# A longer filling before the first transposes, and sampled biases by DMA, in a hybrid decoder layer on one core

## The chip, the cores and the metric

One NeuronCore of one Trainium2 chip runs the whole layer as one program. The metric is device time in microseconds; before the change three runs took 1344.4 to 1345.21 us, median 1344.5 us.

## The reference

The reference is one layer of a decoder for 256 prompt tokens and 8 sampled sequences of 4 new tokens each (32 sampled tokens, 288 in all), model width 2048, in float32:

```
u = rms_norm(x, norm_mix) @ w_in          # q,f,i,g of 8 HGRN2 heads; q,k,v of 16/4 attention heads
a = HGRN2(...)                            # gated linear recurrence with a state per head
b = sliding-window attention(...)         # window 128, QK norm, position bias, one sink per head
x = x + concat([a, b]) @ w_out
x = x + (silu(h @ w_gate) * (h @ w_up)) @ w_down,   h = rms_norm(x, norm_ffn)
```

The attention adds a bias that depends on the head and on the distance between query and key (`rel_bias_table` in 32 distance buckets), and the softmax has one extra logit for each head, the sink. For the sampled tokens the keys are 128 cached ones and the 4 new ones, so a sampled query at place l of its four sees 132 biases, and its row needs the bias row of its head, shifted by l, and the sink of its head.

## The kernel before

All activations stand transposed, features on the 128 partitions and the 288 tokens along the free axis. A weight slab of 1 MB is loaded by the queue of SP into `raw`; ScalarE (ACT) rounds it to the fp32r type (`wh`, helper `high`), VectorE (DVE) keeps the rest (`wl`, helper `low`), and each tile of the product is three passes on TensorE (PE): high weights by high and by low activations (L1721, L1722), then low weights by high activations (L1725), each a product of 128x128 weights with 288 columns. The order of the work on each engine is written out by hand; the engines meet by semaphores. From slab 4 on PE runs through the steps `s` of one loop, and at a step's start or in the middle of its passes (`between`) come the small products of the attention and of the recurrence.

The start is different. SP loads x in four quarters of 512 features and between them the first four pieces of `w_in`. PE first runs `warm(10)`: ten products of `ones`, 128 columns in plain float32 (each of which is two passes), which wait only for a GpSimd (POOL) memset of `ones`. Then PE transposes the 16 rows of the norm's gain (L1686), runs `warm(5)`, waits for the gain's copy on DVE (L1079), transposes the sampled tokens (`xs_transposes`, L1612) and the first four tiles of x (`x_transpose`, L1606), and runs `warm(3)`. DVE scales and splits the sampled tokens (L1083 to L1086), ACT writes the high part of each x tile (L709) and DVE the low part (L1092); then `first_part(0)` to `first_part(3)` are the products of the four quarters (L1639, L1643, L1648), with the transposes of the next quarter between them. Counters such as `gain_done`, `xs_done`, `ssq_zero`, `xs_split` release each of these steps.

```
warm(10)
...transpose of the gain...
warm(5)
pe.wait_ge(gain_done, 1)
xs_transposes()
for k in range(4):
    x_transpose(k)
warm(3)
```

The biases come at the steps s = 4 and 5. At s = 4 one product (L1702) makes `by_dist`, for each head the bias by distance; DVE copies it (L1138). At s = 5 `bias_of_rows` (L1706 to L1711) makes the 132 biases and the sink of every sampled row by eight products with the selector `rows_of`, and DVE copies them to `s_bias` and `head_g[:, 3:4]` (L1142, L1143). POOL stores `by_dist` to the DRAM line `bias_line` (L547), spreads it to `bias_rows` (L549) and loads from there the biases of the prompt (`load_bias`, L558). The sampled biases are first read at step 23 (`s_bias_place`). The sampled attention's last product, `sampled_out` (L1864 to L1872), goes through the eight sequences: four products of 128 rows with the cached values, then four of 32 rows with the new values, added to the same places of one bank.

Of the kernel before, what the change touches and what calls it, by code (L numbers as in the profile page):

```python
# [22 lines left out]
F32 = mybir.dt.float32  # L23
# [57 lines left out]
F_ONES, F_TABLE, F_ROWS, F_OWN, F_ONES2 = 1, 2, 4, 6, 7  # L81
# [13 lines left out]
def constants():  # L95

    ident = np.eye(P, dtype=np.float32)

    pair_win = np.zeros((P, 64), np.float32)
    pair_win[np.arange(P), 32 + np.arange(P) // HD] = 1  # L100

    whole_win = np.zeros((P, 64), np.float32)
    whole_win[:, 32:34] = 1
    own = np.zeros((P, NB), np.float32)
    own[np.arange(P), np.arange(P) % TS // LB] = 1
    of_token = np.zeros((P, TS), np.float32)
# [12 lines left out]

    rows_of = np.zeros((BH, LB, P), np.float32)  # L120
    for h in range(BH):
        for l in range(LB):
            rows_of[h, l, 32 * (h // G) + LB * (h % G) + l] = 1
    return small, masks, bucket_of, rows_of.reshape(BH, -1)


def layer_kernel(nc, x_prompt, x_sample, cache_k, cache_v, state_hgrn, norm_mix, w_in, lower_bounds, hgrn_norm,
                 q_norm, k_norm, attn_sinks, rel_bias_table, w_out, norm_ffn, w_gate, w_up, w_down,
                 c_small, c_masks, c_bucket, c_rows,
# [11 lines left out]
    with ExitStack() as ctx:  # L141
# [23 lines left out]
        head_g = sb("head_g", [P, 4])  # L165
# [54 lines left out]
        rows_of = reg_a[0:BH, 384:896]  # L220
        table = reg_a[0:33, 896:912]
        by_dist = reg_a[0:BH, 912:1296]
        sink_col = reg_a[0:BH, 1296:1297]
# [35 lines left out]
        xs_done = sem("xs_done")  # L259
# [5 lines left out]
        params_t = sem("params_t")  # L265
        params_done = sem("params_done")
# [15 lines left out]
        gain_t = sem("gain_t")  # L282
        gain_done = sem("gain_done")
        z_made = sem("z_made")
        is_made = sem("is_made")
        ssq_zero = sem("ssq_zero")
        ssq_done = sem("ssq_done")
        diag_made = sem("diag_made")
        rms_spread = sem("rms_spread")
# [19 lines left out]
        line_out = sem("line_out")  # L309
        bias_in = [sem("bias_in0"), sem("bias_in1")]  # L310
# [208 lines left out]
        def _(pool):  # L519
            nc.gpsimd.memset(ones, 1.0).then_inc(filled, 1)  # L520
            for loaded in x_in:
                pool.wait_ge(loaded, 16)
            pool.dma_start(bucket_of, c_bucket).then_inc(early_in, 16)
            pool.dma_start(rows_of, c_rows).then_inc(early_in, 16)
            pool.dma_start(table[0:N_BUCKETS, :], rel_bias_table).then_inc(early_in, 16)
            with nc.allow_non_contiguous_dma(reason="sixteen sinks"):
                pool.dma_start(sink_col, attn_sinks.rearrange("o h -> h o")).then_inc(early_in, 16)
# [8 lines left out]
            pool.wait_ge(xs_split, 3)  # L536
# [11 lines left out]
            pool.wait_ge(line_out, 16)  # L548
            pool.dma_start(bias_rows, bass.AP(bias_line.tensor, 0, [[384, BH], [0, P], [1, 384]])).then_inc(line_out, 16)  # L549
# [115 lines left out]
        def _(act):  # L665
# [27 lines left out]
            def x_squares(quarter):  # L693
                act.wait_ge(ssq_zero, 2)
                act.wait_ge(x_in[quarter], 16)
                act.wait_ge(x_sample_in, 16)
                if quarter:
                    act.wait_ge(ssq_done, 2 * quarter + 1)
                for j in range(2 if quarter else NTT):
                    nc.scalar.activation(reg_g[:, 2 * j:2 * j + 2, 0:256],  # L700
                                         xtok[:, j, 512 * quarter:512 * quarter + 512]
                                         .rearrange("p (a c) -> p a c", a=2),
                                         ACT.Square, accum_out=rs_parts[:, j, quarter:quarter + 1]).then_inc(ssq_done, 1)

            def x_tile(k):
                if k == 0:
                    act.wait_ge(gain_done, 1)
# [208 lines left out]
            act.wait_ge(ssq_zero, 1)  # L916
# [137 lines left out]
        def _(dve):  # L1054
# [20 lines left out]
            def norm1():  # L1075
                nc.vector.memset(rs, 0.0).then_inc(ssq_zero, 1)
                nc.vector.memset(rs_parts[:, :, :], 0.0).then_inc(ssq_zero, 1)
                dve.wait_ge(gain_t, 1)
                nc.vector.tensor_copy(gains[:, 0, :], mx[:, 3, 0:KD]).then_inc(gain_done, 1)  # L1079
                dve.wait_ge(gain_done, 1)  # L1080
                dve.wait_ge(xs_done, 1)
# [6 lines left out]
                for k in range(KD):  # L1088
                    if k % 2 == 0:
                        dve.wait_ge(xt_copied_a, k // 2 + 1)  # L1090
                    dve.wait_ge(acth_done, k + 1)
                    nc.vector.scalar_tensor_tensor(out=act_l[:, k, 0:TP], in0=x_slot[k % 4],  # L1092
                                                   scalar=gains[:, 0, k:k + 1], in1=act_h[:, k, 0:TP].bitcast(F32), op0=ALU.mult, op1=ALU.subtract)\
                        .then_inc(actl_done, 1)
                    if k % 2:
                        nc.vector.tensor_copy(xT[:, k, 0:TP], x_slot[k % 4]).then_inc(xt_copied_v, 1)
                    if k == 1:
                        nc.vector.tensor_copy(xT[:, :, TP:T].rearrange("p (g i) t -> p g i t", g=4), xs_turned)\
                            .then_inc(xs_split, 1)
# [13 lines left out]
                dve.wait_ge(params_t, 1)  # L1113
                nc.vector.tensor_copy(gains[:, 1, :], mx[:, 0, R_FFN:R_LB])
                nc.vector.tensor_copy(lbs[:, 0, :], mx[:, 0, R_LB:R_Q])
                nc.vector.tensor_copy(head_g[:, 0:3], mx[:, 0, R_Q:N_ROWS]).then_inc(params_done, 1)
                dve.wait_ge(part_done, 3)
                low(4, None)
                dve.wait_ge(rms_spread, 1)
# [20 lines left out]
            def bias_of_rows():  # L1140
                dve.wait_ge(lut_done, 2)
                nc.vector.tensor_copy(s_bias, mx[:, 2, 0:132])  # L1142
                nc.vector.tensor_copy(head_g[:, 3:4], mx[:, 2, 132:133]).then_inc(lut_copied, 1)  # L1143

# [89 lines left out]
            def s_bias_place():  # L1234
                dve.wait_ge(filled, F_ROWS)
                for b in range(NB):
# [26 lines left out]
            def s_softmax_front():  # L1263
                dve.wait_ge(ss_biased, 3)
                link(nc.vector.tensor_reduce(s_st[:, 0, :], s_scores, AX.X, ALU.max))
                link(nc.vector.tensor_scalar(s_st[:, 0, :], s_st[:, 0, :], head_g[:, 3:4], None, ALU.max))
                nc.vector.tensor_scalar(s_st[:, 1, :], s_st[:, 0, :], -1.0, None, ALU.mult)
                nc.vector.tensor_scalar(s_st[:, 2, :], s_st[:, 0, :], -1.0, head_g[:, 3:4], ALU.mult, ALU.add)\
# [178 lines left out]
            for s in range(4, S_FFN):  # L1447
# [21 lines left out]
                if s == S_LUT + 1:  # L1469
                    bias_of_rows()  # L1470
# [122 lines left out]
        def _(pe):  # L1593
# [15 lines left out]
            def xs_transposes():  # L1609
# [3 lines left out]
                ins.then_inc(xs_done, 1)  # L1613

            def params_transpose():
# [3 lines left out]
                nc.tensor.transpose(mx[:, 0, 0:N_ROWS], param_rows, ident[0:N_ROWS, 0:N_ROWS]).then_inc(params_t, 1)  # L1619

            def spread_rms():
# [6 lines left out]
                ins.then_inc(rms_spread, 1)  # L1628

            def first_part(quarter):  # L1630
# [25 lines left out]
                for n in range(4):  # L1656
                    if quarter == 0 and n == 2:
                        pe.wait_ge(high_done, 1)
                        pe.wait_ge(xs_split, 3)
# [18 lines left out]
            pe.wait_ge(filled, F_ONES)  # L1678
# [9 lines left out]
            pe.wait_ge(gain_done, 1)  # L1688
# [9 lines left out]
            def bias_by_distance():  # L1698
                pe.wait_ge(early_in, 64)
# [3 lines left out]

            def bias_of_rows():
# [4 lines left out]
                for l in range(LB):  # L1709
# [37 lines left out]
            def qk_squares(b):  # L1747
                tiles = range(4 * b, min(4 * b + 4, 10))
                pe.wait_ge(qk_sq, tiles[-1] + 1)
                pe.wait_ge(params_done, 1)  # L1750
# [109 lines left out]
            def sampled_out():  # L1860
# [4 lines left out]
                for b in range(NB):  # L1865
                    for k in range(KVH):
                        mm(out[32 * k:32 * k + 32, b], s_probs_t[:, b, 32 * k:32 * k + 32],
                           v_cache[:, b, HD * k:HD * k + HD], start=True, stop=False)
                    for k in range(KVH):
                        ins = mm(out[32 * k:32 * k + 32, b], s_new_t[:, b, 32 * k:32 * k + 32],  # L1870
                                 v_tok[0:TS, 2, HD * k:HD * k + HD], start=False, stop=True)
# [193 lines left out]
            def at_start(s):  # L2065
                if s == S_LUT:
                    bias_by_distance()
                if s == S_LUT + 1:
                    bias_of_rows()
# [270 lines left out]
```

## Time and profile before

| | us |
|---|---|
| median of three runs | 1344.5 (1344.4 to 1345.21) |
| the profiled execution | 1345.76 |
| its span, first to last instruction | 1344.0 |
| PE busy | 1336.3 (99%) |
| DVE busy | 777.1 (58%) |
| ACT busy | 531.6 (40%) |
| POOL busy | 114.2 (8%) |

The granted TensorE clock was 0.998 of full speed on the mean of the span. The chain of work that ended last is 98% PE. DMA moved 231.43 MB, 172 GB/s on the mean. A row of the timeline gives the start, the time until the group's last instruction ends, engine, line, operation, output <- inputs and count; one row can hold several instructions of one line. Matmuls overlap: a product of 288 columns shows as 0.29 us though the next one starts much sooner, so rates are read from starts.

### The profile page before, as it was taken

How to read it: one execution, taken by the hardware profiler on the slowest of the kernel's cores; microseconds unless marked ns; L12 is line 12 of the kernel's file. 1: busy time of each engine (PE TensorE's matmuls, PEld its weight loads, DVE VectorE, ACT ScalarE, POOL GpSimd, SP SyncE). 2: the span in 40 equal slices, each digit the busy share in tenths (PEclk: the TensorE clock that was granted, in tenths of full speed). 3: DMA queues.
4: the chain of work that ended last, by engine and by line, in shares of the span. 5: the costliest groups of instructions: out<-in, count | busy, mean ns of one | idle time of the engine just before them, and what ended most of it. 6: DMA issues, size and time to landing. Idle time of an engine off the chain costs nothing.

```text
span 1344.0 us, 25308 instructions
## 1 busy us (share of the span) xinstructions
PE 1336.3 (99%) x11069; PEld 1306.4 (97%) x11069; DVE 777.1 (58%) x1025; ACT 531.6 (40%) x631; POOL 114.2 (8%) x153
## 2 busy tenths in 40 slices
PE   9999999999999999999999999999999999999999
PEld 9999999888999999999999999999999999999998
DVE  5556766799538475555464545545554555546455
ACT  6448975323343353333333333333323333333332
POOL 1111420223100530000000000000000000000000
PEclk9999999999999999999999999999999999999999
DMA  8995554657744556555555655556555555655552
GB/s 271 291 297 136 151 162 120 180 145 219 248 137 157 166 149 184 161 163 162 175 160 157 177 165 160 157 169 172 162 161 162 178 158 161 164 175 160 157 176 84
DMA packets 316244, 231.43 MB, mean 172 GB/s; under 512 B 5074, under 2 KB 285851, under 8 KB 315846
## 3 DMA queue, kind: packets, MB, share of 16 engines
q1 hardware_dynamic: 309516, 205.82, 53.2%
q0 software_dynamic: 6112, 23.59, 5.6%
q8 instruction: 87, 1.43, 0.4%
q10 hardware_dynamic: 506, 0.42, 0.1%
q14 instruction: 23, 0.19, 0.0%
HBM read 220.01 MB, written 14.97 MB: 175 GB/s over the span
## 4 chain that ended last, share of the span: by engine, by line
PE 98%; DVE 1%; ACT 1%; issue 0%; POOL 0%; ACTq 0%; DVEq 0%; POOLq 0%
PE acc L1721 30%; PE acc L1725 30%; PE acc L1722 29%; PE mx L1911 1%; PE mx L1823 0%; PE acc L1643 0%; PE mx L1795 0%; PE acc L1639 0%; PE acc L1681 0%; PE mx L2002 0%; PE mx L1810 0%; PE mx L1975 0%; DVE wl L1067 0%; PE acc L1648 0%; PE mx L2037 0%; PE mx L1606 0%
## 5 line engine op out<-in xcount | busy, mean ns | idle before, releaser
L1721 PE MATMUL acc<-act_h,wh 128*128 128x288 f32 x2160 | 584.1, 299 | 0.0
L1722 PE MATMUL acc<-act_l,wh 128*128 128x288 f32 x2160 | 580.7, 295 | 0.0
L678 ACT ACTIVATE wh<-raw 128x2048 fp32r<-128x2048 f32 x191 | 364.7, 1910 | 237.4 <-PE acc L1725 234.1
L1067 DVE TENSOR_TENSOR wl<-raw,wh 128x2048 fp32r<-128x2048 f32 x192 | 440.1, 2292 | 5.2 <-ACT wh L678 5.1
L1721 PEld LDWEIGHTS acc<-act_h,wh 128*128 128x128 f32 x2160 | 406.5, 188 | 5.9 <-issue 5.0
L1722 PEld LDWEIGHTS acc<-act_l,wh 128*128 128x128 f32 x2160 | 405.4, 188 | 0.1
L1725 PE MATMUL acc<-act_h,wl 128*128 128x288 f32 x2160 | 313.5, 297 | 0.0
L1725 PEld LDWEIGHTS acc<-act_h,wl 128*128 128x128 f32 x2160 | 293.9, 188 | 4.9 <-issue 4.0
L1721 PE MATMUL acc<-mix_h,wh 128*128 128x288 f32 x832 | 228.3, 299 | 0.0
L1722 PE MATMUL acc<-mix_l,wh 128*128 128x288 f32 x832 | 227.8, 295 | 0.0
L1721 PEld LDWEIGHTS acc<-mix_h,wh 128*128 128x128 f32 x832 | 157.1, 189 | 1.7 <-issue 1.7
L1722 PEld LDWEIGHTS acc<-mix_l,wh 128*128 128x128 f32 x832 | 156.1, 188 | 0.0
L1725 PE MATMUL acc<-mix_h,wl 128*128 128x288 f32 x832 | 142.3, 296 | 0.0
L1583 DVE TENSOR_TENSOR reg_x<-acc,reg_x 128x288 f32<-128x288 f32 x164 | 73.8, 455 | 94.5 <-PE acc L1725 94.5
L1725 PEld LDWEIGHTS acc<-mix_h,wl 128*128 128x128 f32 x832 | 120.2, 188 | 0.0
L1539 DVE TENSOR_TENSOR reg_t<-acc,reg_t 128x288 f32<-128x288 f32 x44 | 20.2, 458 | 125.9 <-PE acc L1725 125.8
L1016 ACT ACTIVATE reg_t<-reg_t 128x288 f32<-128x288 f32 x44 | 19.6, 446 | 185.3 <-DVE reg_t L1539 185.3
L1019 ACT ACTIVATE mix_h<-reg_t 128x288 fp32r<-128x288 f32 x44 | 19.6, 446 | 179.1 <-DVE reg_t L1547 179.1
L1547 DVE TENSOR_TENSOR reg_t<-acc,reg_t 128x288 f32<-128x288 f32 x44 | 20.1, 458 | 119.1 <-PE acc L1725 119.1
L1432 DVE TENSOR_TENSOR reg_x<-acc,reg_x 128x288 f32<-128x288 f32 x32 | 14.3, 452 | 37.5 <-PE acc L1725 37.5
L1541 DVE TENSOR_TENSOR reg_t<-reg_t 128x288 f32<-128x288 f32 x44 | 20.2, 458 | 22.6 <-ACT reg_t L1016 22.6
L1551 DVE TENSOR_TENSOR mix_l<-reg_t,mix_h 128x288 fp32r<-128x288 f32 x44 | 20.2, 458 | 22.6 <-ACT mix_h L1019 22.6
(295 smaller groups left out, 779.6 us busy)
## 6 DMA issues: line engine op xcount, KB each, us to landing
raw<-in_w_gate_dram SPq DMA_DIRECT2D x44, 1024.0 KB, 5.6
raw<-in_w_up_dram SPq DMA_DIRECT2D x44, 1024.0 KB, 5.6
raw<-in_w_down_dram SPq DMA_DIRECT2D x44, 1024.0 KB, 5.1
raw<-in_w_in_dram SPq DMA_DIRECT2D x43, 1024.0 KB, 6.1
raw<-in_w_out_dram SPq DMA_DIRECT2D x16, 1024.0 KB, 5.5
reg_x<-in_state_hgrn_dram POOLq DMA_DIRECT2D x16, 256.0 KB, 5.1
out_dram<-reg_x POOLq DMA_DIRECT2D x16, 256.0 KB, 3.7
bias_rows<-bias_line POOLq DMA_DIRECT2D x1, 3072.0 KB, 16.9
```

The lines of the kernel that those rows point to most:

```text
L678: nc.scalar.activation(wh[:, s % WH, :], raw[:, s % RAW, :], ACT.Copy).then_inc(high_done, 1)
L1016: nc.scalar.activation(tmp[:, 2 + t % 2, :], tmp[:, t % 2, :], ACT.Silu).then_inc(gate_silu, 1)
L1019: nc.scalar.activation(mix_h[:, FC * (c % 2) + t, :], tmp[:, 4 + t % 2, :], ACT.Copy)\
L1067: nc.vector.tensor_tensor(wl[:, s % WL, :], raw[:, s % RAW, :], wh[:, s % WH, :].bitcast(F32), ALU.subtract).then_inc(low_done, 1)
L1539: nc.vector.tensor_tensor(tmp[:, t % 2, :], ps, rstd2, ALU.mult).then_inc(gate_scaled, 1)
L1541: nc.vector.tensor_tensor(tmp[:, 2 + t % 2, :], tmp[:, 2 + t % 2, :], rstd2, ALU.mult)\
L1547: nc.vector.tensor_tensor(tmp[:, 4 + t % 2, :], ps, tmp[:, 2 + t % 2, :], ALU.mult)\
L1551: nc.vector.tensor_tensor(mix_l[:, slot, :], tmp[:, 4 + t % 2, :], mix_h[:, slot, :].bitcast(F32), ALU.subtract)\
L1583: nc.vector.tensor_tensor(xT[:, m, :], acc[n][:, 0:T], xT[:, m, :], ALU.add)\
L1721: mm(out, w_h[:, i, cols], a_hi[:, place(i), :], start=(i == 0), stop=False)
L1722: mm(out, w_h[:, i, cols], a_lo[:, place(i), :], start=False, stop=False)
L1725: ins = mm(out, w_l[:, i, cols], a_hi[:, place(i), :], start=False, stop=(i == k - 1))
```

## The change

- The filling is new. DVE first sets the whole of `mix_h` (8 x 288 elements on each partition) to ones, and PE waits for that. 16 products of 288 columns in fp32r, with 128 of these ones as weights, stand where `warm(10)` stood; the gain's transpose follows; then 4 and 45 more, the 45 in groups of three that read their 288 ones in different orders (two-dimensional strides, offsets of 4 and 8 elements) or write them in one. Only after these 49 come the transposes of the sampled tokens. `warm(3)` stays.
- `bias_of_rows` goes: its eight products on PE, its two copies on DVE and the loads of `rows_of` and of `sink_col`. In their place POOL sets `s_bias` and a new tile `s_sink` to zero, and loads the sinks by four DMAs and, from `bias_line`, the biases by four DMAs, ahead of the spread to `bias_rows`. `s_bias_place` waits for the eight.
- `sampled_out` runs the 32 products with the cached values first and the 32 with the new ones after them.
- Counters are merged: `turned` stands for the four transposes and spreads of PE, `norm_set` for six steps of DVE.

```
-            warm(10)
+            pe.wait_ge(norm_set, N_WIDE)
+            warm_wide(16, (1, 288))
             pe.wait_ge(small_in, 16)
             pe.wait_ge(gain_in, 16)
-            nc.tensor.transpose(mx[:, 3, 0:KD], param_rows[0:KD], ident[0:KD, 0:KD]).then_inc(gain_t, 1)
-            warm(5)
-            pe.wait_ge(gain_done, 1)
+            nc.tensor.transpose(mx[:, 3, 0:KD], param_rows[0:KD], ident[0:KD, 0:KD]).then_inc(turned, 1)
+            warm_wide(4, (1, 288))
+            warm_wide(3, (4, 36), (144, 2), (1, 4))
+            warm_wide(3, (4, 36), (512, 2), (1, 4))
...
+            warm_wide(3, (16, 9), (512, 2), (1, 16))
+            warm_wide(3, (4, 36), (512, 2), (1, 4), out=((4, 36), (144, 2), (1, 4)))
+            warm_wide(3, (1, 288), at=4)
+            warm_wide(3, (1, 288), at=8)
+            warm_wide(3, (1, 288))
+            pe.wait_ge(filled, F_ONES)
+            pe.wait_ge(norm_set, N_GAIN)
             xs_transposes()
...
+            def warm_wide(n, *dims, at=0, out=((1, 288),)):
+                for _ in range(n):
+                    mm(pattern(acc[3][:, 0:512], 0, *out), wide[:, 0:P], pattern(wide, at, *dims), start=True, stop=True)
...
             def norm1():
-                nc.vector.memset(rs, 0.0).then_inc(ssq_zero, 1)
+                nc.vector.memset(mix_h[:, :, :].bitcast(F32), 1.0).then_inc(norm_set, 1)
+                nc.vector.memset(rs, 0.0).then_inc(norm_set, 1)
...
-            def bias_of_rows():
-                pe.wait_ge(lut_copied, 1)
-                for l in range(LB):
-                    mm(mx[:, 2, 0:132], rows_of[:, P * l:P * l + P], by_dist[:, 127 - l:127 - l + 132],
-                       start=(l == 0), stop=(l == LB - 1))
-                for l in range(LB):
-                    ins = mm(mx[:, 2, 132:133], rows_of[:, P * l:P * l + P], sink_col,
-                             start=(l == 0), stop=(l == LB - 1))
-                ins.then_inc(lut_done, 1)
...
+            for k in range(KVH):
+                pool.dma_start(s_bias[32 * k:32 * k + G * LB, :],
+                               bass.AP(bias_line.tensor, 384 * G * k + WIN - 1, [[384, G], [-1, LB], [1, WIN + LB]]))\
+                    .then_inc(rows_in, 16)
...
                 for b in range(NB):
                     for k in range(KVH):
                         mm(out[32 * k:32 * k + 32, b], s_probs_t[:, b, 32 * k:32 * k + 32],
-                           v_cache[:, b, HD * k:HD * k + HD], start=True, stop=False)
+                           v_cache[:, b, HD * k:HD * k + HD], start=(b == 0), stop=False)
+                for b in range(NB):
                     for k in range(KVH):
```

## Rows read from the trace of the kernel before

**Rows 1.** Busy time by stretch: length, then each engine's, granted clock, DMA.

```profile
8.10:11.50 3.40, 1.71 (x12) 1.31 (x11) 3.37 (x8) 3.40 (x8) 0.00 (x0) 1.00 1.07 391
11.50:15.00 3.50, 3.50 (x16) 3.44 (x17) 3.50 (x6) 2.83 (x9) 0.00 (x0) 0.51 1.05 386
...
44.00:240.00 196.00, 195.83 (x1622) 184.07 (x1624) 117.29 (x187) 125.59 (x224) 38.98 (x57) 1.00 0.67 189
```

**Rows 2.** Who PE waited for in all: total us, times, longest.

```profile
PE mx L1702 <- DVE rstd L1121: 1.1, 1, 1.1
```

**Rows 3.** Timeline of PE from the start to the first products.

```profile
1.01 4.25 PE L1681 MATMUL acc<-reg_a 128*128 128x128 f32 x20 [1.01 <-POOL reg_a L520]
...
5.35 1.38 PE L1681 MATMUL acc<-reg_a 128*128 128x128 f32 x10
6.57 0.60 PE L1612 MATMUL acc<-small,reg_qkf 128*128 128x128 f32 x4
...
7.88 0.83 PE L1681 MATMUL acc<-reg_a 128*128 128x128 f32 x6
9.64 0.37 PE L1639 MATMUL acc<-act_h,wh 128*128 128x288 f32 x1 [0.94 <-DVE act_l L1086]
...
11.32 0.44 PE L1643 MATMUL acc<-act_l,wh 128*128 128x288 f32 x1 [0.76 <-DVE act_l L1092]
```

**Rows 4.** Busy time of L1681 alone: length, PE, PEld, granted clock, DMA.

```profile
1.00:4.60 3.60, 3.59 (x17) 3.60 (x18) 1.00 0.74 193
```

**Rows 5.** Timeline of DVE in the first 10 us.

```profile
0.82 0.06 DVE L1076 MEMSET rs<- 128x3 f32 x1 [0.82 <-PEq L2326]
...
7.28 0.69 DVE L1083 TENSOR_TENSOR reg_t<-acc,gains 128x512 f32<-128x512 f32 x1 [1.65 <-PE acc L1612]
8.01 0.43 DVE L1084 CAST act_h<-reg_t 128x512 fp32r<-128x512 f32 x1
```

**Rows 6.** Costliest groups of the page: count, busy us, mean ns, idle before.

```profile
L1067 DVE TENSOR_TENSOR wl<-raw,wh 128x2048 fp32r<-128x2048 f32 x192 | 440.1, 2292 | 5.2 <-ACT wh L678 5.1
```

**Rows 7.** Timeline of PE in the first quarter's products.

```profile
13.21 0.44 PE L1643 MATMUL acc<-act_l,wh 128*128 128x288 f32 x1
...
14.65 0.43 PE L1643 MATMUL acc<-act_l,wh 128*128 128x288 f32 x1
```

**Rows 8.** Forms of L1911: duration in ns min/median/max, first and last start.

```profile
L1911 PE MATMUL mx<-reg_qkf x864: 176/183/271, 245.1 to 317.4; 128*32 128x16 f32 x102, 128*32 128x32 f32 x39, 128*16 128x16 f32 x26, 128*64 128x64 f32 x6
```

**Rows 9.** Timeline of PE around the products of the sampled biases.

```profile
48.08 2.27 PE L1725 MATMUL acc<-act_h,wl 128*128 128x288 f32 x16
50.27 1.16 PE L1707 MATMUL mx<-reg_a 16*128 16x132 f32 x8
...
52.15 0.40 PE L1721 MATMUL acc<-act_h,wh 128*128 128x288 f32 x1
52.39 0.30 PE L1722 MATMUL acc<-act_l,wh 128*128 128x288 f32 x1
```

**Rows 10.** Timeline of PE in the sampled attention's last product and after it.

```profile
237.97 0.32 PE L1867 MATMUL mx<-reg_x 128*32 128x64 f32 x8
238.22 0.31 PE L1870 MATMUL mx<-reg_v,reg_t 32*32 32x64 f32 x8
...
241.91 1.33 PE L1725 MATMUL acc<-act_h,wl 128*128 128x288 f32 x8
```

**Rows 11.** Timeline of PE at the first products of the levels.

```profile
245.10 0.75 PE L1911 MATMUL mx<-reg_qkf 128*32 128x32 f32 x63
```

**Rows 12.** Timeline of POOL's queue: its loads and stores.

```profile
20.89 0.72 POOL L523 DMA_DIRECT2D reg_a<-const_bucket_dram  x1 [19.94 <-DMA reg_qkf<-in_x_prompt_dram]
...
71.11 2.14 POOL L558 DMA_DIRECT2D reg_a<-bias_rows  x4 [16.09 <-DMA bias_rows<-bias_line]
```

**Rows 13.** Where DVE reads the prompt's biases: durations in ns, first and last start.

```profile
L1209 DVE TENSOR_TENSOR reg_a<-mx,reg_a x4: 690/958/1225, 116.9 to 159.5; 128x512 f32<-128x512 f32 x2, 128x1024 f32<-128x1024 f32 x2
```

More of the change, by code:

```diff
@@ L80 @@
 LEVELS = [0, 1, 2, 4, 8, 16, 32, 64]
-F_ONES, F_TABLE, F_ROWS, F_OWN, F_ONES2 = 1, 2, 4, 6, 7
+F_ONES, F_SAMPLED, F_TABLE, F_ROWS, F_OWN, F_ONES2 = 1, 3, 4, 6, 8, 9
+T_GAIN, T_SAMPLED, T_PARAMS, T_RMS = 1, 2, 3, 4
+N_WIDE, N_RS, N_PARTS, N_GAIN, N_SAMPLED, N_PARAMS = 1, 2, 3, 4, 5, 6
 NG, HG = 2, 4
@@ L118, in constants @@
     bucket_of = (np.arange(33)[:, None] == row[None]).astype(np.float32)
-    rows_of = np.zeros((BH, LB, P), np.float32)
-    for h in range(BH):
-        for l in range(LB):
-            rows_of[h, l, 32 * (h // G) + LB * (h % G) + l] = 1
-    return small, masks, bucket_of, rows_of.reshape(BH, -1)
+    return small, masks, bucket_of
 def layer_kernel(nc, x_prompt, x_sample, cache_k, cache_v, state_hgrn, norm_mix, w_in, lower_bounds, hgrn_norm,
                  q_norm, k_norm, attn_sinks, rel_bias_table, w_out, norm_ffn, w_gate, w_up, w_down,
-                 c_small, c_masks, c_bucket, c_rows,
+                 c_small, c_masks, c_bucket,
                  y_prompt, y_sample, prompt_k, prompt_v, prompt_state, sample_k, sample_v, sample_state):
@@ L164, in layer_kernel @@
         gains = sb("gains", [P, 2, KD])
-        head_g = sb("head_g", [P, 4])
+        head_g = sb("head_g", [P, 3])
+        s_sink = sb("s_sink", [P, 1])[:, :]
         sinks = sb("sinks", [P, BH])
@@ L309, in layer_kernel @@
         line_out = sem("line_out")
+        rows_in = sem("rows_in")
         bias_in = [sem("bias_in0"), sem("bias_in1")]
@@ L520, in _ @@
             nc.gpsimd.memset(ones, 1.0).then_inc(filled, 1)
+            nc.gpsimd.memset(s_bias, 0.0).then_inc(filled, 1)
+            nc.gpsimd.memset(s_sink, 0.0).then_inc(filled, 1)
             for loaded in x_in:
@@ L523, in _ @@
             pool.dma_start(bucket_of, c_bucket).then_inc(early_in, 16)
-            pool.dma_start(rows_of, c_rows).then_inc(early_in, 16)
             pool.dma_start(table[0:N_BUCKETS, :], rel_bias_table).then_inc(early_in, 16)
-            with nc.allow_non_contiguous_dma(reason="sixteen sinks"):
-                pool.dma_start(sink_col, attn_sinks.rearrange("o h -> h o")).then_inc(early_in, 16)
+            pool.wait_ge(filled, F_SAMPLED)
+            with nc.allow_non_contiguous_dma(reason="one sink per row"):
+                for k in range(KVH):
+                    pool.dma_start(s_sink[32 * k:32 * k + G * LB, :],
+                                   bass.AP(attn_sinks.tensor, G * k, [[1, G], [0, LB], [1, 1]])).then_inc(rows_in, 16)
             pool.dma_start(sinks[:, :], bass.AP(attn_sinks.tensor, 0, [[0, P], [1, BH]])).then_inc(sinks_in, 16)
@@ L548, in _ @@
             pool.wait_ge(line_out, 16)
+            for k in range(KVH):
+                pool.dma_start(s_bias[32 * k:32 * k + G * LB, :],
+                               bass.AP(bias_line.tensor, 384 * G * k + WIN - 1, [[384, G], [-1, LB], [1, WIN + LB]]))\
+                    .then_inc(rows_in, 16)
             pool.dma_start(bias_rows, bass.AP(bias_line.tensor, 0, [[384, BH], [0, P], [1, 384]])).then_inc(line_out, 16)
@@ L1075, in norm1 @@
             def norm1():
-                nc.vector.memset(rs, 0.0).then_inc(ssq_zero, 1)
[L1077 to L1081, printed above, removed]
+                nc.vector.memset(mix_h[:, :, :].bitcast(F32), 1.0).then_inc(norm_set, 1)
+                nc.vector.memset(rs, 0.0).then_inc(norm_set, 1)
+                nc.vector.memset(rs_parts[:, :, :], 0.0).then_inc(norm_set, 1)
+                dve.wait_ge(turned, T_GAIN)
+                nc.vector.tensor_copy(gains[:, 0, :], mx[:, 3, 0:KD]).then_inc(norm_set, 1)
+                dve.wait_ge(norm_set, N_GAIN)
+                dve.wait_ge(turned, T_SAMPLED)
                 by_tile = gains[:, 0, :].rearrange("p (g i) -> p g i", g=4).unsqueeze(3)
@@ L1618, in params_transpose @@
                 pe.wait_ge(params_in, 16 * 5)
-                nc.tensor.transpose(mx[:, 0, 0:N_ROWS], param_rows, ident[0:N_ROWS, 0:N_ROWS]).then_inc(params_t, 1)
+                nc.tensor.transpose(mx[:, 0, 0:N_ROWS], param_rows, ident[0:N_ROWS, 0:N_ROWS]).then_inc(turned, 1)
             def spread_rms():
@@ L1676, in first_part, with pattern @@
                     ins.then_inc(part_done, 1)
-            pe.wait_ge(filled, F_ONES)
+            wide = mix_h[:, :, :].rearrange("p k t -> p (k t)")
+            def pattern(tensor, at, *dims):
+                return bass.AP(tensor.tensor, tensor.offset + at, [list(tensor.ap[0])] + [list(d) for d in dims])
+            def warm_wide(n, *dims, at=0, out=((1, 288),)):
+                for _ in range(n):
+                    mm(pattern(acc[3][:, 0:512], 0, *out), wide[:, 0:P], pattern(wide, at, *dims), start=True, stop=True)
             def warm(n):
@@ L2331 @@
         args.append(nc.dram_tensor(f"in_{name}_dram", a.shape, _mybir.dt.from_np(a.dtype), kind="ExternalInput").ap())
-    for name, a in zip(("small", "masks", "bucket", "rows"), constants()):
+    for name, a in zip(("small", "masks", "bucket"), constants()):
         arrays[f"const_{name}_dram"] = a
```

64 lines of the change are left out of this document (30 added, 34 removed).

## The prediction

> **What bounds the kernel now.** I read busy time by stretch first: from 44 to 240 us PE is busy 195.83 of 196.00 us [rows 1], and the page's shares of the chain say the same of the rest. So PE sets the end; a microsecond more or less of PE's work after 44 us is one of the result, unless something else becomes late. Before 44 us it is less plain, and there I read PE's timeline and its list of waits. PE's start is a run of products of ones from 1.01 us [rows 3], then the transposes from 6.57 us, then two waits for DVE's low parts, 0.94 and 0.76 us long [rows 3]. The only wait after those that counts is 1.1 us for `rstd` [rows 2], a chain on DVE and ACT that itself starts from PE's work. No wait of PE is for a transfer. All of x had landed when POOL's queue was let go at 20.89 us [rows 12], long before PE needs its last quarter. The clock fell once: in the stretch from 8.1 to 11.5 us PE was busy 1.71 us, and in the next, to 15 us, the granted clock was 0.51 [rows 1].
>
> **The filling.** Before, the path goes: POOL's short memset, 10 products, the gain's transpose, 5 products, transposes at 6.57 us. After, it is DVE's memset of 2304 elements, 16 products, the transpose, 49 products, transposes.
>
> The memset. No DVE memset of this size is in the trace; the one shown starts at 0.82 us and takes 0.06 [rows 5]. DVE's slowest near row is the two-input operation: 2.29 us for 2048 elements against 0.69 for 512 [rows 5, 6], so 1.04 ns an element and 0.16 us fixed. The fastest is the cast, 0.43 us for 512 elements [rows 5], so 0.53 ns an element after the same fixed part. That gives 1.3 to 2.5 us for the memset; neither row is nearer, I take the middle, 1.9. PE then starts at about 2.75 us, with bounds 2.15 and 3.35, not at 1.01. The Trainium skill's page "VectorE: DVE Perf Modes" states in "Zero memsets can be issued as uint32 (trn2)" that a memset takes one cycle per element whatever its type; at the 0.96 GHz of that page this is an estimate of 2.4 us, the slow end, and the sum below would be 0.5 us higher. No row here decides it.
>
> The rates. A product of 288 columns starts every 0.24 us while the granted clock is at its lower level, 1.2 GHz (13.21 to 14.65 us in six steps) [rows 7], and every 0.132 us at the upper one, 2.4 GHz (16 in 2.27 us, of which the last takes 0.29) [rows 9]. At the start the clock was low, whatever the column says: 17 passes of the old filling took 3.59 us, 0.21 each [rows 4], against 0.11 later (6 in 0.83 us) [rows 3]. It rose some 3.7 us after the first product. The "TensorE: Matmul & The Clock Gate" page of the Trainium skill gives in "Back-to-back issue gap" N/2.4 + 2.5 ns for a warm product, 122.5 ns at 288 columns; the trace has 132, so the trace's figure stands, and by the page's one the sum would be 0.5 us lower.
>
> The sum. If the clock rises 3.7 us after the start again, 3.7/0.24 = 15.4 of the 65 products are slow. The other 49.6 take 49.6 x 0.132 = 6.55 us, the gain's transpose with its change of shape some 0.2. So the transposes start at 2.75 + 3.7 + 0.2 + 6.55 = 13.2 us, 6.6 us later than 6.57. Bounds: 65 products all at the upper rate from 2.15 us give 10.9 us (+4.4); all at the lower from 3.35 give 19.2 us (+12.6). I take +6.6, since a start from rest with a rise after 3.7 us is what the trace shows.
>
> The orders. 36 of the products read or write in strides. L1911 reads plain and strided columns (`right_halves`), and its median of 183 ns stands against a least of 176 [rows 8]: no cost of strides is seen, though at 16 columns each. From below, zero; from above, half rate: 36 x 0.108 = 3.9 us. I take zero, as the strided row is the nearest.
>
> Is any of it hidden? What follows the transposes is a chain of PE, ACT and DVE with no transfer in it that is late, so the whole chain moves by 6.6 us: I count it in full. The inputs lie ready earlier than needed, which is worth nothing while no wait is for them. DVE's other memsets move by 1.9 us; ACT, which waits for one, uses it only for a warming operation.
>
> **The clock's fall.** The stretch at 0.51 cost 3.5 x 0.49 = 1.7 us of PE's work, and PE was busy throughout it [rows 1]. It followed the two waits on DVE, and these stay: the same transposes, `warm(3)` and DVE chain come behind the new filling. I take it that the clock falls again, 0; the other end is -1.7 us.
>
> **The sampled biases.** Without the eight products (16 passes) the last product of the low pass, at 48.08 + 15 x 0.132 = 50.06 us, is followed by the next tile's second one at 50.32 instead of 52.39 [rows 9]: -2.05 us, in a stretch where PE has no other wait, so it reaches the end. The bounds are close, 1.9 to 2.1. DVE's two copies were not waited for by PE and give nothing. On POOL, two early loads go and four come, about 1 us of issuing, between 20.89 us and work that waits for PE anyway. The four bias loads stand ahead of `bias_rows`: at the price of the four loads of L558, 2.14 us [rows 12], the prompt's biases come 2 us later relative to the rest. Those were issued at 71.11 us, and DVE first reads them at 116.9 [rows 13]: some 40 us of cover. If that were gone, PE would wait for the softmax by the excess. The new wait of DVE for the sampled biases, with the copies of the cached keys queued behind it, comes over 100 us after they are loaded: 0.
>
> **The order in `sampled_out`.** 16 groups of eight take from 237.97 to 241.91 us, 3.94 in all, each change between 128 and 32 rows included [rows 10]. The nearest products of 32-column weights with no such change are 63 passes of 32 columns in 0.75 us [rows 11]; less a last one of 0.18, four of them start every 0.036 us. For 64 columns I double that: 32 fours x 0.072 = 2.3 us and 0.1 for the one change left, so -1.5 us. Bounds: 0, if the changes cost nothing, and -2.7, if 64 columns cost no more than 32. PE goes straight on with the low pass, so the gain reaches the end.
>
> **Sum.** +6.6 - 2.05 - 1.5 = +3.05 us. The profiled execution took 1345.76 us (span 1344.0), so it would be 1348.8; the median of the runs shown is 1.26 below that execution, and the forecast is 1344.5 + 3.05 = 1347.5 us.
>
> **Rivals.**
> - The clock doesn't fall again. For it: the granted clock of a stretch depends on where PE's waits lie in it, and they move by 6.6 us. Against it: the same two waits of 1.7 us in all come in the same 2.6 us. Time: 1347.55 - 1.7 = 1345.9. Chance 0.25.
> - The filling runs at the upper rate throughout or nearly so, and is not what it seems from the start of the old one. 65 x 0.132 + 0.2 + 2.75 = 11.5 us: +5.0 in place of +6.6, 1345.9. For it, only the clock column, which shows 1.00 there; against it, the 0.21 us per pass [rows 4]. Chance 0.12.
> - Strided orders read at half rate: +3.9, 1351.4. For it: at 288 columns in fp32r nothing like them is in the trace. Against it: the medians of L1911 [rows 8]. Chance 0.12.
> - The other side: the filling's length is hidden, because the first quarters' products end with what transfers or the `rstd` chain set, not with their start. It decides if those had 6.6 us of waiting left on PE; the lists show 1.1 [rows 2]. Time: 1344.5 - 2.05 - 1.5 = 1340.9. Chance 0.05.
>
> **How the numbers follow.** The forecast has 0.46; its own range, from the memset, the moment of the rise and the gain in `sampled_out`, is 1346.0 to 1349.2. 0.2%, 2.7 us, is about what a measurement of this kernel can tell from no change: 1341.8 to 1347.2 is "within". Within hold nearly all of the first two rivals (0.22 and 0.10) and some 0.4 of the forecast (0.18): 0.50. Faster is the last rival with a little of the tails, 0.06; slower the rest, 0.44. The range that leaves out 2 in 10 (the hidden filling, most of the half-rate orders and the tails) is 1344.6 to 1350.4.
>
> **What would show it.** In the timeline after: DVE's memset of 1.3 to 2.5 us at 0.8; the wide products from about 2.75 us, a step that falls from 0.24 to 0.132 us some 3.7 us later, and the groups of three all at the same step; the first transpose of x or the sampled tokens at 13.2 us; two waits for `act_l` of 0.9 and 0.8 us behind it and a stretch at 0.5 after them; no L1707 or L1710; `sampled_out` in 2.4 us rather than 3.9. The prediction is wrong if the transposes start before 11.5 us or after 15, if PE's products between them and the `rstd` wait take other than some 30 us, or if a new wait for the biases appears on DVE.

## The result and the profile after

The changed kernel takes 1348.71 us (median of five, 1348.3 to 1350.21), the kernel before, beside it on the same chip, 1345.01 (five, 1344.4 to 1345.22): ratio 1.0028, 95% interval 1.0016 to 1.0040, so 3.7 us slower. The profiled execution took 1348.42 us, with a span of 1346.6; before, 1345.76 and 1344.0. So the two traces that are compared here differ by 2.6 us, not by 3.7: the profiled execution of before was some 0.8 us over its own median, that of after 0.3 under.

The page of after, first its line on busy time and then the line of the chain by engine: PE sets the end as before.

```profile
PE 1336.5 (99%) x11088; PEld 1307.9 (97%) x11088; DVE 778.8 (58%) x1024; ACT 531.6 (39%) x631; POOL 117.8 (9%) x161
...
PE 98%; DVE 1%; ACT 1%; issue 0%; ACTq 0%; DVEq 0%
```

DVE's timeline at the start of after (start, us, what, then the idle time ahead of it and its releaser). It answers to [rows 5]: the memset takes 1.98 us for 2304 elements, but begins at 1.30 us, where the short one of before began at 0.82.

```profile
1.30 1.98 DVE L1076 MEMSET mix_h<- 128x2304 f32 x1 [1.30 <-PEq L2338]
```

PE's timeline in the same stretch answers to [rows 3]. PE's first product starts at 3.33 us, when the memset is done at 3.28 (its wait in the code is for that memset; the profile names the last step of the same counter). The transposes of the sampled tokens (L1610 here) start at 14.51 us, 7.94 later than before; the two waits for `act_l` behind them are as long as they were, 0.93 and 0.78 us.

```profile
3.33 4.21 PE L1683 MATMUL acc<-mix_h 128*128 128x288 f32 x16 [3.33 <-DVE rs_parts L1078]
7.47 0.23 PE L1693 MATMUL mx<-small,reg_a 16*128 16x16 f32 x1
7.63 7.04 PE L1683 MATMUL acc<-mix_h 128*128 128x288 f32 x49
14.51 0.60 PE L1610 MATMUL acc<-small,reg_qkf 128*128 128x128 f32 x4
...
17.58 0.37 PE L1637 MATMUL acc<-act_h,wh 128*128 128x288 f32 x1 [0.93 <-DVE act_l L1087]
...
19.26 0.40 PE L1641 MATMUL acc<-act_l,wh 128*128 128x288 f32 x1 [0.78 <-DVE act_l L1093]
```

The steps between the starts of single products: in the first 16 the first step is 0.404 us and the others are 0.240; the first of the 49 is followed after 0.234, the other plain ones mostly after 0.128 to 0.133, and the strided ones after 0.128 to 0.157. The trace's own record of the granted clock has the upper level from 7.51 us on, 4.18 us after the first product.

Busy time by stretch (length, busy time of PE, PEld, DVE, ACT, POOL, granted clock, DMA) answers to [rows 1]: nothing at 0.51 follows the two waits now, and the mean granted clock of the whole span is 1.000.

```profile
8.00:16.00 8.00, 8.00 (x63) 8.00 (x62) 0.75 (x2) 0.57 (x2) 0.00 (x0) 1.00 1.06 388
16.00:20.00 4.00, 2.29 (x15) 1.80 (x15) 3.96 (x10) 4.00 (x10) 0.29 (x1) 1.00 0.54 199
...
44.00:240.00 196.00, 194.69 (x1554) 183.11 (x1554) 122.01 (x189) 126.11 (x223) 41.22 (x61) 1.00 0.68 193
```

PE's timeline at the places of [rows 9] and [rows 10]. The low pass at 54.35 us is followed straight by the next tile, and the last product of the sampled attention is two blocks, 2.06 us from 242.60 to 244.66, where it was 3.94. (One row spans each block; its 64 records are the two passes of 32 products.)

```profile
54.35 2.27 PE L1738 MATMUL acc<-act_h,wl 128*128 128x288 f32 x16
56.46 0.29 PE L1734 MATMUL acc<-act_h,wh 128*128 128x288 f32 x1
...
242.60 1.10 PE L1880 MATMUL mx<-reg_x 128*32 128x64 f32 x64
243.63 1.10 PE L1884 MATMUL mx<-reg_v,reg_t 32*32 32x64 f32 x64
244.66 2.38 PE L1738 MATMUL acc<-act_h,wl 128*128 128x288 f32 x16
```

And POOL's timeline, which answers to [rows 12]. Everything behind the new loads stands later, the two copies of the cache to the outputs (L396) too: 84.06 and 84.67 us, where the first one stood at 76.26 before (L404 there, second block). That is 7.8 us later, while PE, by the column for slabs 7 to 9 below, is only 4.2 us later there.

```profile
59.98 2.28 POOL L546 DMA_DIRECT2D reg_t<-bias_line  x4 [5.87 <-DMA bias_line<-reg_a]
...
78.91 2.17 POOL L558 DMA_DIRECT2D reg_a<-bias_rows  x4 [15.61 <-DMA bias_rows<-bias_line]
...
84.06 0.64 POOL L396 DMA_DIRECT2D out_dram<-in_cache_k_dram  x1
84.67 0.61 POOL L396 DMA_DIRECT2D out_dram<-in_cache_v_dram  x1
```

```profile
76.26 0.61 POOL L404 DMA_DIRECT2D out_dram<-in_cache_k_dram  x1
```

**Where the time went.** DVE makes the low parts of the 192 weight slabs one after the other (L1067, [rows 6]). The start of the n-th in one trace less its start in the trace of before shows where a shift arises. In us, for after and for the experiments told below, each from its one profiled execution:

| slab (its start before) | after | e1 | e2 | e3 | e4 | e5 | e9 | e10 |
|---|---|---|---|---|---|---|---|---|
| 0 (11.9) | +7.94 | -0.32 | +7.70 | +0.20 | +0.96 | +1.87 | -0.41 | -0.32 |
| 1 (19.3) | +6.48 | -1.78 | +6.24 | +0.34 | -0.46 | +0.41 | -1.88 | -1.76 |
| 5 (44.3) | +6.27 | -1.98 | +6.03 | +0.34 | -0.67 | +0.38 | -1.91 | -1.96 |
| 7 (60.1) | +4.21 | -4.04 | +6.05 | +0.41 | -2.74 | -1.68 | -3.97 | -4.02 |
| 14 (109.1) | +4.76 | -3.60 | +6.05 | +0.41 | +0.43 | +0.91 | -3.97 | -4.02 |
| 29 (233.3) | +4.64 | -3.55 | +5.94 | +0.35 | +0.38 | +0.90 | -3.98 | -4.09 |
| 30 (248.9) | +2.75 | -5.43 | +5.93 | -0.81 | +1.89 | -1.01 | -5.86 | -5.99 |
| 40 (343.1) | +2.69 | -5.45 | +5.50 | -1.33 | +1.38 | -1.39 | -6.23 | -1.90 |
| 191 (1324.9) | +2.69 | -5.45 | +5.49 | -1.33 | +1.38 | -1.39 | -6.24 | -1.90 |

For after the column reads: +7.94 from the filling, -1.46 where before had its stretch at 0.51, -0.21 to slab 5, -2.06 for the eight products, +0.55 between slabs 7 and 14, -0.12, -1.89 in `sampled_out`, -0.06; then nothing from slab 40 on, for 980 us. The -0.21 is not assigned.

The +0.55 can be followed in the trace. A slab that lands at 99.18 us is rounded by ACT at 99.21, DVE makes its low part at 101.16 after an idle 2.66 us, and DVE's next step (L1192), 0.42 us each time, then paces eight products of PE that take 1.32 us, where they took 0.77 before (100.42 us there):

```profile
104.64 1.32 PE L1778 MATMUL mx<-reg_t,reg_a 32*128 32x288 f32 x8
```

### The profile page after: what moved, and what is told of

The parts are those of the page before. It is cut to its first block, busy times and chain, and to the rows that moved or that the text cites. A ratio compares the mean times of both kernels' runs of the same rounds, so it can differ in the third digit from the quotient of the medians.

```text
span 1346.6 us, 25354 instructions
## 1 busy us (share of the span) xinstructions
PE 1336.5 (99%) x11088; PEld 1307.9 (97%) x11088; DVE 778.8 (58%) x1024; ACT 531.6 (39%) x631; POOL 117.8 (9%) x161
## 4 chain that ended last, share of the span: by engine, by line
PE 98%; DVE 1%; ACT 1%; issue 0%; ACTq 0%; DVEq 0%
PE acc L1734 30%; PE acc L1738 30%; PE acc L1735 29%; PE mx L1925 1%; PE acc L1683 1%; PE mx L1836 0%; PE mx L1808 0%; PE acc L1641 0%; PE acc L1637 0%; PE mx L2016 0%; PE mx L1823 0%; PE mx L1989 0%; DVE wl L1067 0%; PE acc L1646 0%; PE mx L2051 0%
## 5 line engine op out<-in xcount | busy, mean ns | idle before, releaser
L1067 DVE TENSOR_TENSOR wl<-raw,wh 128x2048 fp32r<-128x2048 f32 x192 | 440.3, 2293 | 6.9 <-ACT wh L678 6.8
```

What stands on the lines that cost most here:

```text
L1067: nc.vector.tensor_tensor(wl[:, s % WL, :], raw[:, s % RAW, :], wh[:, s % WH, :].bitcast(F32), ALU.subtract).then_inc(low_done, 1)
```

## The experiments

The theory was that the filling stands on the path in full and outweighs what the other parts give. The rivals: that it is partly hidden, that its strided orders are what costs, and that the clock's fall has to do with it. Every run has its own runs of the kernel before beside it; ratios are against those.

**e1, the change without its filling.** The old filling in the changed kernel:

```
-            pe.wait_ge(norm_set, N_WIDE)
-            warm_wide(16, (1, 288))
+            pe.wait_ge(filled, F_ONES)
+            warm(10)
...
-            warm_wide(4, (1, 288))
...
-            warm_wide(3, (1, 288))
+            warm(5)
```

> The changed kernel with the old filling (ten and five plain float32 products of 128 columns, no memset of mix_h). Theory 1, read from where the two traces part: the new filling costs 7.9 us at the transposes and gives 1.5 to 1.7 us back because the clock does not fall behind it, the products that are gone give 2.06, the new order in the sampled attention 1.89, and transfers that come later relative to TensorE cost 0.45. Then here the transposes start at 6.6 us, the clock falls to half at about 11.5 us as before, and the time is 1345.0 - 2.06 - 1.89 + 0.45 or less = 1341.1 to 1341.5. Rival: the clock's fall has nothing to do with the filling and differs from one execution to the next; then it can be absent here too and the time is 1.6 us less, 1339.6.

Measured: 1341.84 us (11 runs, 1340.32 to 1343.6) against 1344.81 (27 runs), ratio 0.9971 (0.9962 to 0.9980). That is over both forecasts, 1341.1 to 1341.5 and the rival's 1339.6. Without the filling the change gains 3 us, and the filling costs 1348.71 - 1341.84 = 6.9 us. Of the versions run, it has the lowest median; e5 and e9 lie clear below both kernels too. Its profiled execution, 1340.32 us, was its fastest, so its column above shows more than its median does. PE's timeline of it: the transposes (L1609) start at 6.25 us, for [rows 3]'s 6.57.

```profile
1.00 3.93 PE L1686 MATMUL acc<-reg_a 128*128 128x128 f32 x20 [1.00 <-POOL reg_a L512]
...
6.25 0.60 PE L1609 MATMUL acc<-small,reg_qkf 128*128 128x128 f32 x4
...
9.32 0.37 PE L1636 MATMUL acc<-act_h,wh 128*128 128x288 f32 x1 [0.93 <-DVE act_l L1086]
...
11.00 0.40 PE L1640 MATMUL acc<-act_l,wh 128*128 128x288 f32 x1 [0.78 <-DVE act_l L1092]
```

The busy time of its first stretches shows the same waits as before and no fall of the clock behind them (in [rows 1] 0.51 there):

```profile
8.00:16.00 8.00, 6.29 (x47) 5.80 (x46) 7.57 (x15) 7.40 (x19) 0.00 (x0) 1.00 1.06 388
11.50:15.00 3.50, 3.50 (x29) 3.50 (x29) 3.49 (x5) 2.90 (x11) 0.00 (x0) 1.00 1.05 386
```

So the fall can stay away with the old filling too.

**e2, the new filling alone.** The kernel before with the memset of `mix_h` and the 65 products in place of its 15; its biases, its `sampled_out` and POOL's queue are the old ones.

```
-            warm(10)
+            pe.wait_ge(ssq_zero, 1)
+            warm_wide(16, (1, 288))
...
-            warm(5)
+            warm_wide(4, (1, 288))
...
+            warm_wide(3, (1, 288))
```

> The kernel before with the new filling alone (memset of mix_h, 65 products of 288 ones). Theory 1: transposes at 14.5 us, no fall of the clock behind them, 1345.0 + 7.9 - 1.6 = 1351.3. Rival (part of the filling is hidden and the 2.7 to 3.7 us of the whole change come from elsewhere): under 1349.

Measured: 1351.79 us (5 runs, 1351.3 to 1352.56), ratio 1.0052 (1.0039 to 1.0064): +6.98 us against 1344.81. The transposes start at 14.26 us, and the step of -1.46 between slabs 0 and 1 is there too. Together with e1 it closes the sum: 1341.84 + 6.98 = 1348.8, and the whole change takes 1348.71. No wait hides the filling: the time shows 0.7 us less than the 7.7 us at the transposes, and the -1.46 of the clock, which is no part of the filling's length, is more than that.

**e5, the filling cut to 20 products.** The changed kernel without the 45 in groups of three:

```
             warm_wide(4, (1, 288))
-            warm_wide(3, (4, 36), (144, 2), (1, 4))
...
-            warm_wide(3, (1, 288))
             pe.wait_ge(filled, F_ONES)
```

> The changed kernel with the first 20 wide products of the filling alone (the 45 behind them go). Theory 1 (the filling is on the path with its whole length): the transposes start at 14.5 - 45 x 0.14 = 8.2 us and the time is 1348.7 - 6.3 = 1342.4, or up to 1.6 more in executions in which the clock falls again behind a filling that is so short. Rival (the wait for the input hides part of a filling of any length): the time falls by less than 5 us, over 1343.7, with the clock at full speed throughout.

Measured: 1343.07 us (11 runs, 1341.46 to 1344.55) against 1345.07 (27 runs), ratio 0.9983 (0.9974 to 0.9992), 0.7 us over the forecast 1342.4 and below the rival's 1343.7. The 45 products cost 1348.71 - 1343.07 = 5.6 us of time, and 14.51 - 8.45 = 6.06 us at the transposes:

```profile
8.45 0.60 PE L1610 MATMUL acc<-small,reg_qkf 128*128 128x128 f32 x4
```

**e6, the same number in one order.** All 49 products behind the gain's transpose read their ones straight:

```
-            warm_wide(4, (1, 288))
-            warm_wide(3, (4, 36), (144, 2), (1, 4))
...
-            warm_wide(3, (1, 288))
+            warm_wide(49, (1, 288))
```

> The changed kernel with all 65 products of the filling in the plain order. By the steps in the trace of the changed kernel, 0.140 us in the 36 strided ones against 0.133 in the plain ones, the orders cost 36 x 0.007 = 0.3 us: 49 products in 6.8 us here instead of 7.04. If the steps do not depend on the order but on what else runs then, 7.0 us.

Measured: 1348.17 us in one run, span 1346.4. The 49 take 6.72 us where the orders of after take 7.04, and the transposes start 0.32 us sooner. The orders cost a third of a microsecond; half rate, a rival, would have shown 3.9.

```profile
7.63 6.72 PE L1683 MATMUL acc<-mix_h 128*128 128x288 f32 x49
14.19 0.60 PE L1610 MATMUL acc<-small,reg_qkf 128*128 128x128 f32 x4
```

**e3, the order in `sampled_out` alone**, in the kernel before:

```
-                           v_cache[:, b, HD * k:HD * k + HD], start=True, stop=False)
+                           v_cache[:, b, HD * k:HD * k + HD], start=(b == 0), stop=False)
+                for b in range(NB):
                     for k in range(KVH):
```

> The kernel before with the new order in the sampled attention's last product alone (32 products with the cached values, then 32 with the new ones). Theory 1: the 128 passes take 2.05 us instead of 3.94 and the time falls by 1.9 to 1343.1, since TensorE goes straight on with the low pass. Rival (what comes next waits for something else): the passes are quicker and the time stays at 1345.0.

Measured: 1343.75 us (11 runs, 1342.67 to 1344.71), ratio 0.9992 (0.9983 to 1.0001), 1.06 us below and at the edge of what can be told. The median lies between the forecast, 1343.1, and the rival's 1345.0. The two blocks are 2.06 us long here too, 1.88 less than before, but the column steps by only -1.16 at slab 30: PE stands still for 0.57 us among the transposes behind the low pass, without a releaser. The -0.52 after slab 30 isn't the order's: e2 and e4, with the old order, step by -0.43 and -0.51 there.

```profile
238.30 1.10 PE L1867 MATMUL mx<-reg_x 128*32 128x64 f32 x64
239.34 1.10 PE L1871 MATMUL mx<-reg_v,reg_t 32*32 32x64 f32 x64
240.36 2.38 PE L1725 MATMUL acc<-act_h,wl 128*128 128x288 f32 x16
...
243.97 0.41 PE L1879 MATMUL acc<-small,reg_x 128*64 128x128 f32 x2 [0.57 <-issue]
```

**e4, the biases by transfers alone**: e1 with the old order in `sampled_out`.

```
-                           v_cache[:, b, HD * k:HD * k + HD], start=(b == 0), stop=False)
-                for b in range(NB):
+                           v_cache[:, b, HD * k:HD * k + HD], start=True, stop=False)
                     for k in range(KVH):
```

> The kernel before with the sampled biases and sinks by transfers alone (old filling, old order). Theory 1: L1707 and L1710 go, -2.06 us; the copies of the caches come 2.3 us later on GpSimd's queue and 4.3 relative to TensorE and hold up weight slabs at 95 to 105 us, +0.45: 1343.4. Rival (the 0.45 us came from the shift by the filling, not from the four loads): 1342.9, and no hole in the broadcasts at about 100 us.

Measured: 1344.78 us (11 runs, 1341.37 to 1347.17), ratio 1.0002 (0.9993 to 1.0011): no gain, where the eight products alone are worth 2. Its profiled execution, 1347.17 us, is the slowest of the eleven and shows two places where such a gain can go. The first is the stretch from slab 7 to slab 14, where the column loses 3.17 us. ACT's timeline shows a rounding at 89.55 us that waited 5.29 us for its slab. The slab comes in 16 parts. In this execution 15 of them had landed by 79.15 us and the last came at 89.53; in that of before the last two came at 77.68 and 81.16. So one part of sixteen held the slab, while the two copies, issued at 76.26 and 76.87, were landing until 91.06.

```profile
75.34 1.92 ACT L678 ACTIVATE wh<-raw 128x2048 fp32r<-128x2048 f32 x1 [4.68 <-DMA raw<-in_w_in_dram]
89.55 1.91 ACT L678 ACTIVATE wh<-raw 128x2048 fp32r<-128x2048 f32 x1 [5.29 <-DMA raw<-in_w_in_dram]
```

PE then waits for ACT, and for DVE, 1.64 us of the 3.17; eight products behind them, paced by DVE as in after, take 1.93 us for 0.77, another 1.16 (the last 0.37 isn't assigned):

```profile
91.52 0.40 PE L1718 MATMUL acc<-act_h,wh 128*128 128x288 f32 x1 [1.04 <-ACT wh L678]
96.68 0.77 PE L1762 MATMUL mx<-reg_t,reg_a 32*128 32x288 f32 x8 [0.60 <-DVE reg_t L1183]
...
99.70 1.93 PE L1762 MATMUL mx<-reg_t,reg_a 32*128 32x288 f32 x8
```

The second place is behind the old `sampled_out`, where the granted clock falls to the lower level, 1.2 GHz, from 242.43 to 245.84 us, with PE busy all the time from 237 us to its end:

```profile
237.00:242.00 5.00, 5.00 (x131) 3.50 (x129) 0.00 (x0) 1.00 (x3) 0.00 (x0) 1.00 1.08 262
242.00:246.00 4.00, 4.00 (x32) 3.87 (x25) 0.00 (x0) 0.60 (x1) 2.91 (x2) 0.57 0.00 0
```

So e3 and e4, -1.06 and -0.03, don't add up to e1's -2.97. In two of e4's eleven runs the mean granted clock was 1.0, and they took 1341.37 and 1344.23 us; the other nine have a median of 1345.99. That points to the clock for a good part of what is missing, but how the runs divide between the two places one trace doesn't show.

**e9, the bias loads behind the cache copies.** From slab 7 to slab 14 after loses 0.55 us, e1 0.44, e5 2.59 and e4 3.17, and e2, with the old POOL queue, nothing. The theory: the two copies of the cache, which the four loads push back against PE's work, slow the slabs. Their start, set against PE's own shift at slab 7, is 3.6 us later than before in after, 3.1 in e1, 2.7 in e4 and 2.2 in e5, where PE loses time, and 1.2, 0.1 and -1.2 in e9, e3 and e2, where it loses none. In e9, which is e1 with the loads moved behind the copies, these start at 73.48 us, before the loads:

```
-            for k in range(KVH):
-                pool.dma_start(s_bias[32 * k:32 * k + G * LB, :],
...
                     cache_v[0, :, LB:WIN].rearrange("b s k d -> b (s k d)"))
+
+            for k in range(KVH):
+                pool.dma_start(s_bias[32 * k:32 * k + G * LB, :],
```

> The changed kernel with the old filling (as e1) and the four loads of sampled biases behind the copies of the caches on GpSimd's queue. Theory 2: the copies of 2 MB from DRAM to DRAM hold up the weight slabs that share the DMA engines with them at 75 to 95 us, and the 2.3 us of the four loads ahead of them move this onto slabs that TensorE needs sooner; here the copies are 2.3 us earlier, the hole in the broadcasts at 95 to 100 us is 0.4 us or more smaller and the time 0.4 to 1 us under e1's 1341.84. Rival: the copies collide wherever they stand in this stretch, since TensorE is 2.06 us ahead of them without the eight products: 1341.8.

Measured: 1342.16 us (11 runs, 1339.6 to 1344.31), ratio 0.9977 (0.9968 to 0.9986). In the trace the loss is gone: the column stands at -3.97 at slab 7 and at slab 14. The time doesn't show it: its median lies 0.3 us above e1's, near the rival's 1341.8. By the trace the theory holds, by the time the run settles nothing.

```profile
73.48 0.61 POOL L396 DMA_DIRECT2D out_dram<-in_cache_k_dram  x1
...
74.66 2.32 POOL L568 DMA_DIRECT2D reg_t<-bias_line  x4
```

**e10, the copies late.** e1 with the two copies behind the stores of the tokens:

```
-            out_dma(pool, sample_k[0, :, 0:WIN - LB].rearrange("b s k d -> b (s k d)"),
...
-            pool.wait_ge(outs, 16 * TOKEN_OUTS)
+            pool.wait_ge(outs, 16 * (TOKEN_OUTS - 2))
+            out_dma(pool, sample_k[0, :, 0:WIN - LB].rearrange("b s k d -> b (s k d)"),
```

> As e1, with the two copies of the caches issued after the tokens' stores (behind step 29) instead of before the prompt's attention. Theory 2: no slab is held up at 75 to 95 us, the shift against the kernel before stays the same from the tenth to the fifteenth slab, and the time is 0.5 to 1.5 us under e1's 1341.84, with less spread. Rival (the slabs are held up by the loads of bias_rows and of cache_v, not by the copies): no change there, 1341.8.

Measured: 1345.71 us (11 runs, 1343.11 to 1346.63), ratio 1.0001 (0.9992 to 1.0010): a miss. The loss between slabs 7 and 14 is gone here too, with the four loads where e1 has them. Two slabs that landed at 90.84 and 94.32 us in e1 landed at 86.31 and 89.46. So the copies do slow the slabs, as far as one trace of each version can tell. But they now start at 248.94 us, and at 269.22 PE comes out of a standstill of 2.64 us that the trace gives no releaser for, with the clock at the lower level from 270.13 to 273.54 behind it. The column goes from -5.99 to -1.90. PE's row, and the busy time of the stretches around it:

```profile
269.22 0.40 PE L1718 MATMUL acc<-act_h,wh 128*128 128x288 f32 x1 [2.64 <-issue]
```

```profile
265.00:270.00 5.00, 2.36 (x76) 1.99 (x75) 4.86 (x11) 0.38 (x1) 0.00 (x0) 1.00 1.16 289
270.00:274.00 4.00, 4.00 (x21) 4.00 (x20) 2.21 (x1) 1.91 (x1) 0.00 (x0) 0.57 0.63 172
```

The standstill comes behind the fourth product of a pass, where the code has PE wait for nothing, and on a slab that PE is reading already, so that a late slab doesn't account for it. The DMA share there is 1.16 at 289 GB/s. Its cause stays open. Of the eleven runs one has a mean granted clock of 1.0, and at 1343.11 us it is the quickest.

## Why the prediction held, and what in it did not

The time, 1348.7 us, lies in the forecast's own range of 1346.0 to 1349.2, and the mechanism is the one forecast: the filling stands in full on the path, and two gains make up about half of it. The working forecast +3.05 us; the traces show +2.69 at the last slab and +2.6 in the span, the medians +3.7. But some of that agreement is luck, two errors that cancel: +1.3 us in the filling's size and -1.5 in the clock. None of the signs that would have shown the forecast wrong came: the transposes start at 14.51 us, from there to the `rstd` wait are 33.6 us for 35.2 before, and DVE has no wait for a bias.

- **The filling is on the path: right.** e2 and e1 put it at 6.98 and 6.9 us, by times. The rival that it is hidden (1340.9) is refuted.
- **Its size: +6.6 forecast, +7.94 at slab 0.** The step is the sum of the start. The memset's length was right (1.98 for 1.9; the two rows give 1.4 to 2.6, with 2.0 between them, and that the middle fits is luck), but it began at 1.30 and not at 0.82: with that PE started at 3.33 and not at 2.75, 0.58 of the 1.3 us. The first 16 products and the gain's transpose took 4.30 us (3.33 to 7.63) where the sum has 3.98, 0.32 more: the first step was 0.404, and the clock rose 4.18 us after the first product and not 3.7. The orders cost 0.32 (e6), and I had taken zero. The 49 products in the straight order took 6.56 us to the transposes (e6) for 6.47, the last 0.1. On the memset, the Trainium skill's "one cycle per element" ("VectorE: DVE Perf Modes", "Zero memsets can be issued as uint32 (trn2)") gave an estimate of 2.4 us; the trace has 1.98 for the 2304 elements, and the trace decides.
- **The clock's fall: the step that failed.** "I take it that the clock falls again, 0." It didn't fall, and the -1.46 between slabs 0 and 1 is its price, near the 1.7 that the rival gave it (1345.9 in all, which the longer filling kept from coming true). The reason given, that the same two waits come in the same 2.6 us, was no reason: in e1 they come as in before, 0.93 and 0.78 us at 9.32 and 11.00, and nothing falls. Nor is it the new filling alone that keeps it up: the mean granted clock, which tells that it fell but not where, was 1.0 in 8 of the 27 runs of before beside e1, in 7 of 11 of e1, in 6 of 11 of e3. With the new filling it was 1.0 in all ten runs of after and e2, and with its first 20 products in 9 of 11 (e5). By times the fall is worth less than by the trace: the eight runs of before at 1.0 have a median of 1344.55 us and the other nineteen 1345.11, 0.56 apart; in e1 it is 1340.95 and 1342.0, 1.05 apart. What decides between executions, and what gives the rest back, stays open.
- **The eight products: -2.05 forecast, -2.06 measured** between slabs 5 and 7. The rows of the products around them gave the sum to 0.01 us.
- **POOL's queue: "some 40 us of cover", 0 forecast; +0.55 in after.** I followed the moved steps to what reads them (the prompt's biases) and stopped there. The cover was real: no wait for a bias appeared. What I left out is that the cache copies behind the loads move too, and that they slow the slabs that PE needs (e10 against e1). In after it is half a microsecond, in other alignments (e4, e5) 2.6 to 3.2, in one trace each.
- **`sampled_out`: -1.5 forecast, -1.89 measured.** The step was the doubling of the 32-column rate: 2.06 us for 2.4. It was nearer than the bound, "no more than 32", which would have made it some 1.25.
- **Half-rate orders** (1351.4) and the **filling at the upper rate throughout** (1345.9) are refuted by e6 and by the 0.240 us of the first 16 steps. For the upper rate the Trainium skill has N/2.4 + 2.5 ns for an isolated product, an estimate of 122.5 ns at 288 columns ("TensorE: Matmul & The Clock Gate", "Back-to-back issue gap"); the plain steps here are 0.128 to 0.133 us, as [rows 9] had them.

Still open beside the clock: why e1's median gains 3.0 us where its one trace gains 5.5, and e9's and e1's medians agree where their traces differ by 0.8. With a clock that rises and falls at another moment in each execution, one trace of these kernels is uncertain by more than a microsecond.

## What to carry to other kernels

Work that fills a wait is free only up to the length of the wait: before lengthening it, look for idle time on the engine at that place, and if there is none, count every product of it at the step rate of the level the clock is at there. When steps are put into a queue, follow also what stands behind them and is read by nobody soon, since a bulk copy that moves can slow the loads that the path needs. And where a stall of 1 to 2 us comes and goes between executions, one trace can't tell whether a change removed it: use several runs and their granted clocks.

## What was not expected of the hardware

- With the same old filling the clock rose at 3.86 (e9), 3.89 (e10), 4.04 (e1), 4.70 (before), 5.12 (e3) and 6.91 us (e4); with the new one, whose first product is 2.33 us later, at 6.87 (e2), 7.41 (e6), 7.51 (after) and 7.98 (e5). A late rise costs on the spot: e4's transposes start at 7.53 us, e1's at 6.25.
- Products that read 288 ones in strides start every 0.128 to 0.157 us against 0.128 to 0.133 for most straight ones; the slowest read four elements at each of four places 512 apart, 18 times over.
- A change between weights of 128 and of 32 rows was worth about 0.13 us: the same 64 products take 3.94 us in 16 groups, with 15 changes between them, and 2.06 in two blocks with one, so 1.88 us for 14 changes less. The two orders also differ in how soon a place of the bank is added to again, and no run separates the two.
